# Expert loop of a two-layer block: w_up in whole rows, w_down one item behind, bias rows in fp32r, unused row blocks cleared early

### Which function is being tuned?

```python
def moe(x, w_router, b_router, w_up, b_up, w_down, b_down):
    ...
    logits = (xf @ w_router + b_router).astype(jnp.float32)
    top_v, top_i = lax.top_k(logits, TOP_K)
    w = jax.nn.softmax(top_v, axis=-1)
    ...
    xs = xf[tok]
    h = lax.ragged_dot(xs, w_up, sizes) + b_up[sorted_e]
    g, lin = jnp.split(h, 2, axis=-1)
    g = jnp.minimum(g, SWIGLU_LIMIT)
    lin = jnp.clip(lin, -SWIGLU_LIMIT, SWIGLU_LIMIT)
    act = g * jax.nn.sigmoid(SWIGLU_ALPHA * g) * (lin + 1.0)
    y = lax.ragged_dot(act, w_down, sizes) + b_down[sorted_e]
    y = y * w.reshape(-1)[order][:, None].astype(y.dtype)
    return jax.ops.segment_sum(y, tok, num_segments=n).reshape(B, T, D)
```

### What does the change do?

The loop is shifted: turn i does w_up of item i and then w_down of item i-1. Item 0's w_up stands before the loop, the last item's w_down behind it. A unit of w_up is now 128 whole rows (8 KB each), loaded with one transfer of 1 MB, and it feeds all four up banks. The clamps of the activation (take) run at the end of the turn, the rest (finish) in the next turn. Bias rows are two fp32r parts, loaded by GpSimd, and their matmuls open the accumulation in place of closing it. The blocks of the result that may stay unused are cleared by GpSimd transfers (31 blocks of 512 KB) during a matrix product of the first layer, and no longer in the loop. The diff, without the lines that only rename banks or counts:

```diff
+class After:
+    def __init__(self, last):
+        self.last = last
...
                     self.sp(sp, pairs, pieces, following, unrolled)
+                if meanwhile:
+                    @block.gpsimd
+                    def _(pool):
+                        meanwhile(pool)
...
-        br1, br2 = tb("b_up_rest", [EXPERTS, 2 * D]), tb("b_up_rest2", [EXPERTS, 2 * D])
-        parts = tb("b_up_parts", [EXPERTS, 3, 2 * D], BF16)
+        parts = tb("b_up_parts", [EXPERTS, 2, 2 * D], F32R)
...
-                link(dve.tensor_tensor(br1[:, :], bu[:, :], parts[:, 0, :], ALU.subtract))
-                link(dve.tensor_copy(parts[:, 1, :], br1[:, :]))
-                link(dve.tensor_tensor(br2[:, :], br1[:, :], parts[:, 1, :], ALU.subtract))
-                dve.tensor_copy(parts[:, 2, :], br2[:, :]).then_inc(s["parts_ready"], 1)
+                dve.tensor_tensor(parts[:, 1, :], bu[:, :], parts[:, 0, :].bitcast(F32), ALU.subtract)\
+                   .then_inc(s["parts_ready"], 1)
...
+                link(dve.tensor_copy(total[:, 0:1], line[0:1, 2, EXPERTS - 1:EXPERTS]))
+                link(dve.tensor_scalar(total[:, 1:2], line[0:1, 2, EXPERTS - 1:EXPERTS], -1.0, None, ALU.add))
...
+        nth = lambda i, u: u if i is None else UNITS * i + (u - SPLIT) if not isinstance(i, After) else \
+            UNITS * i.last + (UNITS - SPLIT + u)
+        raw_at = lambda i, u: u % RAW if i is None else (u + 2) % RAW
...
-            def items(eng, body, skipped=None):
+            def items(eng, first, body):
                 n = eng.value_load(total[0:1, 0:1], min_val=1, max_val=ITEMS)
-                with eng.Fori(0, ITEMS) as i:
+                with eng.Fori(first, ITEMS) as i:
                     with eng.If(i < n):
                         body(i)
-                    if skipped:
-                        with eng.Else():
-                            skipped(i)
                     eng.nop()
-                return n
+                return eng.value_load(total[0:1, 1:2], min_val=0, max_val=ITEMS - 1)
...
+                def load(i, u, e, down):
+                    if i is not None or u >= RAW:
+                        held(sp, None, s["split_ready"], nth(i, u) - (RAW - 1))
+                    r = raw_at(i, u)
+                    if down is None:
+                        sp.dma_start(raw[r], w_up[bass.ds(e * D + u * P, P), :]).then_inc(raw_loaded[r], 16)
+                    else:
+                        src = w_down[bass.ds(e * D + down * 2 * P, 2 * P), :].rearrange("(k q) n -> q k n", q=P)
+                        sp.dma_start(raw[r].rearrange("p (k n) -> p k n", k=2), src).then_inc(raw_loaded[r], 16)
                 def body(i):
                     e = sp.value_load(work[0:1, bass.ds(i, 1)], min_val=0, max_val=EXPERTS - 1)
-                    for u in range(UNITS):
-                        held(sp, None, s["split_ready"], UNITS * i + u + 1)
-                        dst = raw[u % RAW].rearrange("p (k n) -> p k n", k=2)
-                        if u < 8:
-                            c, j = u // 4, u % 4
-                            src = w_up[bass.ds(e * D + j * 2 * P, 2 * P), :].rearrange("(k q) (s n) -> q k s n", q=P, s=2)
-                            for k in range(2):
-                                sp.dma_start(dst[:, k, :].rearrange("p (s n) -> p s n", s=2),
-                                             src[:, k, :, c * 512:(c + 1) * 512]).then_inc(raw_loaded[u % RAW], 16)
-                        else:
-                            src = w_down[bass.ds(e * D + (u - 8) * 2 * P, 2 * P), :].rearrange("(k q) n -> q k n", q=P)
-                            for k in range(2):
-                                sp.dma_start(dst[:, k, :], src[:, k, :]).then_inc(raw_loaded[u % RAW], 16)
-                        if u == 0:
-                            held(sp, None, s["up_ready"], 2 * i + 1)
-                            sp.dma_start(biasb[:, :], bias_rows[bass.ds(e * 3, 3), :]).then_inc(s["bias_loaded"], 16)
-                sp.wait_ge(s["counted"], 2)
-                items(sp, body)
+                    before = sp.value_load(work[0:1, bass.ds(i - 1, 1)], min_val=0, max_val=EXPERTS - 1)
+                    for u in range(8):
+                        load(i, u, e, None)
+                    for u in range(8, UNITS):
+                        load(i, u, before, u - 8)
+                sp.wait_ge(s["counted"], 1)
+                e0 = sp.value_load(work[0:1, 0:1], min_val=0, max_val=EXPERTS - 1)
+                for u in range(8):
+                    load(None, u, e0, None)
+                last = items(sp, 1, body)
+                e = sp.value_load(work[0:1, bass.ds(last, 1)], min_val=0, max_val=EXPERTS - 1)
+                for u in range(4):
+                    load(After(last), u, e, u)
...
+                def bias(i):
+                    e = pool.value_load(work[0:1, bass.ds(i, 1)], min_val=0, max_val=EXPERTS - 1)
+                    pool.dma_start(biasb[:, :], bias_rows[bass.ds(e * 2, 2), :]).then_inc(s["bias_loaded"], 16)
                 def body(i):
                     held(pool, carrier, s["xg_turned"], i + 1)
                     gather(i + 1)
+                    held(pool, carrier, s["bias_used"], i + 1)
+                    bias(i + 1)
+                bias(0)
                 gather(0)
-                items(pool, body)
+                items(pool, 0, body)
...
-                def unit(i, u):
-                    held(pe, None, s["split_ready"], RAW + UNITS * i + u + 1)
+                def turn_act(i):
+                    for c in range(2):
+                        held(pe, None, s["act_ready"], 2 * i + c + 1)
+                        for k in range(4):
+                            mm = pe.transpose(bank[6 + c][:, k * P:(k + 1) * P], at[:, (4 * c + k) * P:(4 * c + k + 1) * P], ident[:, :])
+                        mm.then_inc(s["act_turned"], 1)
+                def bias(i):
+                    held(pe, None, s["bias_loaded"], 16 * i + 16)
+                    for h in range(4):
+                        mm = pe.matmul(bank[h][:, :], ones2[:, :], biasb[:, h * 512:(h + 1) * 512], start=True, stop=False)
+                    mm.then_inc(s["bias_used"], 1)
+                def up(i, u):
+                    held(pe, None, s["split_ready"], nth(i, u) + 1)
+                    for h in range(4):
+                        at_ = slice(h * 512, (h + 1) * 512)
+                        mm = three(bank[h][:, :], (xh, xl), u, (uh[:, u % SPLIT, at_], ul[:, u % SPLIT, at_]), False, u == 7)
+                    mm.then_inc(s["unit_used"], 1)
+                def down(i, u, d):
+                    held(pe, None, s["split_ready"], nth(i, u) + 1)
                     for k in range(2):
                         for h in range(2):
                             at_ = slice(k * 1024 + h * 512, k * 1024 + (h + 1) * 512)
-                            ws = (uh[:, u % SPLIT, at_], ul[:, u % SPLIT, at_])
-                            if u < 8:
-                                c, kk = u // 4, 2 * (u % 4) + k
-                                mm = three(bank[2 * c + h][:, :], (xh, xl), kk, ws, kk == 0, False)
-                            else:
-                                kk = 2 * (u - 8) + k
-                                mm = three(bank[6 + h][:, :], (ah, al), kk, ws, kk == 0, kk == KT - 1)
+                            kk = 2 * d + k
+                            mm = three(bank[4 + h][:, :], (ah, al), kk, (uh[:, u % SPLIT, at_], ul[:, u % SPLIT, at_]),
+                                       kk == 0, kk == KT - 1)
                     mm.then_inc(s["unit_used"], 1)
-                def bias(c):
-                    for h in range(2):
-                        mm = pe.matmul(bank[2 * c + h][:, :], ones3[:, :], biasb[:, h * D + c * 512:h * D + (c + 1) * 512],
-                                       start=False, stop=True)
-                    mm.then_inc(s["up_ready"], 1)
                 def body(i):
                     held(pe, None, s["xg_ready"], 2 * i + 2)
-                    for u in range(4):
-                        unit(i, u)
-                    held(pe, None, s["bias_loaded"], 16 * i + 16)
-                    bias(0)
-                    held(pe, None, s["act_ready"], 2 * i + 2)
-                    for u in range(4, 7):
-                        unit(i, u)
-                    turn_act(i, 0)
-                    unit(i, 7)
-                    bias(1)
-                    held(pe, None, s["actT_ready"], 2 * i + 1)
-                    held(pe, None, s["y_kept"], 2 * i + 1)
-                    unit(i, 8)
-                    unit(i, 9)
-                    turn_act(i, 1)
+                    held(pe, None, s["linear_taken"], 2 * i)
+                    bias(i)
+                    up(i, 0)
+                    up(i, 1)
+                    turn_act(i - 1)
+                    for u in range(2, 6):
+                        up(i, u)
+                    held(pe, None, s["actT_ready"], 2 * i)
```

(205 more changed lines are left out.)

49 lines of the change are left out of this document (17 added, 32 removed).

### What does the profiler show before the change?

How to read it: one execution, slowest core, us unless ns; L and a number is a source line. 1 busy time by engine, 2 the same in 40 slices (tenths; PEclk the granted TensorE clock), 3 DMA queues, 4 the chain that set the end, 5 groups by cost and what they waited for, 6 DMA issues and landing times. The chain is left out here.

```text
span 3512.7 us, 40204 instructions
## 1 busy us (share of the span) xinstructions
PE 3022.6 (86%) x12711; PEld 2354.4 (67%) x12711; DVE 1960.7 (56%) x2163; ACT 1615.2 (46%) x1820; POOL 130.6 (4%) x137
## 2 busy tenths in 40 slices
PE   6759687988789889699977399999999999999947
PEld 5548344777678768578766377777777777777725
DVE  2442443223323332333344389889898888898853
ACT  2322322321322222233352277777777777777722
POOL 0000000000000000000000200000000000000010
PEclk9979665999999999655587599999999999999968
DMA  4112000222222222300011399999999999999970
GB/s 152 60 48 96 0 0 0 72 96 72 72 76 100 88 72 61 50 1 0 0 49 40 116 357 340 359 362 349 346 361 358 341 354 353 355 343 359 357 283 24
DMA packets 282912, 607.94 MB, mean 173 GB/s; under 512 B 22391, under 2 KB 47625, under 8 KB 282778
## 3 DMA queue, kind: packets, MB, share of 16 engines
q1 hardware_dynamic: 266778, 554.53, 43.2%
q0 software_dynamic: 9152, 27.30, 2.3%
q10 hardware_dynamic: 6912, 25.17, 1.8%
HBM read 575.54 MB, written 31.36 MB: 173 GB/s over the span
## 5 line engine op out<-in xcount | busy, mean ns | idle before, releaser
L1415 PE MATMUL bank<-unit_high,hT_high 128*128 128x512 f32 x1680 | 681.3, 406 | 49.7 <-DVE hT_low L1497 42.8
L1486 DVE TENSOR_TENSOR unit_low<-weight_ring,unit_high 128x2048 fp32r<-128x2048 f32 x280 | 632.2, 2288 | 137.8 <-ACT unit_high L1532 137.8
L1417 PE MATMUL bank<-unit_high,hT_low 128*128 128x512 f32 x1680 | 666.6, 397 | 0.0
L1416 PE MATMUL bank<-unit_low,hT_high 128*128 128x512 f32 x1680 | 666.2, 397 | 0.0
L172 DVE TENSOR_TENSOR split_low<-weight_ring,split_high 128x2048 fp32r<-128x2048 f32 (+1 forms) x92 | 208.1, 2270 | 674.7 <-ACT split_high L169 674.7
L1532 ACT ACTIVATE unit_high<-weight_ring 128x2048 fp32r<-128x2048 f32 x280 | 520.4, 1907 | 89.5 <-DMA weight_ring<-in_w_up 79.5
L169 ACT ACTIVATE split_high<-weight_ring 128x2048 fp32r<-128x2048 f32 (+1 forms) x92 | 173.7, 1897 | 709.9 <-PE bank L152 678.7
L1415 PEld LDWEIGHTS bank<-unit_high,hT_high 128*128 128x128 f32 x1680 | 316.5, 188 | 160.7 <-DVE unit_low L1486 61.1
L1417 PEld LDWEIGHTS bank<-unit_high,hT_low 128*128 128x128 f32 x1680 | 317.0, 189 | 77.1
L1416 PEld LDWEIGHTS bank<-unit_low,hT_high 128*128 128x128 f32 x1680 | 317.3, 189 | 70.4
L1486 DVE TENSOR_TENSOR unit_low<-raw_units,unit_high 128x2048 fp32r<-128x2048 f32 x140 | 317.3, 2287 | 2.0 <-ACT unit_high L1532 1.3
(11 more groups left out here) (398 smaller groups left out, 4180.2 us busy)
## 6 DMA issues: line engine op xcount, KB each, us to landing
weight_ring<-in_w_up SPq DMA_DIRECT2D x420, 512.0 KB, 7.6
raw_units<-in_w_up SPq DMA_DIRECT2D x140, 512.0 KB, 9.2
weight_ring<-in_w_down SPq DMA_DIRECT2D x140, 512.0 KB, 9.9
raw_units<-in_w_down SPq DMA_DIRECT2D x140, 512.0 KB, 10.3
weight_ring<-in_w_in SPq DMA_DIRECT2D x36, 1024.0 KB, 7.2
expert_out<-expert_rows ACTq DMA_DIRECT2D x36, 512.0 KB, 6.7
weight_ring<-in_w_up SPq DMA_DIRECT2D x16, 1024.0 KB, 6.3
weight_ring<-in_w_down SPq DMA_DIRECT2D x16, 1024.0 KB, 6.3
```

Source lines behind the costliest of these rows:

```text
L1415: pe.matmul(bk, h[:, k, :], wh, start=first, stop=False)
L1416: pe.matmul(bk, h[:, k, :], wl, start=False, stop=False)
L1417: return pe.matmul(bk, l[:, k, :], wh, start=False, stop=last)
L1486: dve.tensor_tensor(ul[:, u % SPLIT, :], raw[u % RAW], uh[:, u % SPLIT, :].bitcast(F32), ALU.subtract)\
```

### How long did it take before?

| | |
|---|---|
| median of 3 executions | 3525.67 us (3520.16 to 3527.14) |
| span of the profiled execution | 3512.7 us |
| PE busy over the span | 3022.6 us (86%) |
| DVE busy over the span | 1960.7 us (56%) |
| ACT busy over the span | 1615.2 us (46%) |
| from 2420 to 3220 us (inside the expert loop): PE, DVE, ACT busy | 769.93, 712.73, 600.49 us of 800 |
| the same stretch: granted PE clock, DMA share, rate | 1.00, 0.94, 352 GB/s |
| 2455 to 2458, ahead of a bias load: DMA share, rate | 0.45, 175 GB/s |
| 2426 to 3200 (20 items): PE weight load of the bias matmuls idle before, by issue | 14.6 us, 40 times |

### What did the forecast say?

The prediction took TensorE, not the weight transfers, to bound the expert loop. Its terms summed as 3525.7 - 49 (turns) - 11 (zeros at the end) + 9 (new bubble) = 3474 us, range 3452 to 3500.

### What happened to the run time?

Run time went down by 1.5%.

The changed kernel took 3475.31 us (median of 4, 3467.37 to 3486.13) against 3526.4 us (3520.16 to 3538.34) before: the ratio is 0.9851, with a 95% interval of 0.9821 to 0.9881. The forecast was 3474 us. The total met it, but its terms did not all do so.

What follows compares the result with a forecast made beforehand.

Steps and rivals of the forecast that it cites:

- TensorE bounds the loop, not the transfers: Expert loop: an item takes 38.55 us, 33.7 of it matmuls; its transfers would take 33.5 us at 408 GB/s.
- Saving per turn, 1.4 us forecast: Expert loop: three filled holes, the first two partly overlapping, save 1.4 us per item, 49 us over 35 items.
- the wait for hT_low: Expert loop: the next item's activations are split while the previous w_down runs, so 25.4 us in 20 items go.
- Loads that start earlier: Expert loop: TensorE's 30.8 us of waiting for unit_low go because the weight loads start earlier.
- One bias group in place of two, 0.4 us: Expert loop: one bias group per item instead of two saves one of two gaps of about 0.4 us.
- The end without blocks of zeros, 11 us: Kernel end: the last result no longer waits for blocks of zeros, cleared in the first layer; about 11 us go.
- Fill and drain, 9 us: Behind the loop: the last w_down stands alone after 12 empty turns and an exposed activation, adding about 9 us.
- Zeros in the first layer and the router, nothing: First layer and routing: 16 MB of zeros meet mostly idle transfers, saved copies lie beside a TensorE wait; together nothing.
- The strongest rival: Expert loop: later-landing 1 MB loads and a nearly full VectorE add 2.5 us per item, giving 3561 us; slower 0.04.
- 35.6 us of work per item: Expert loop: VectorE has about 35.6 us of work per item, so it still fits under the forecast 37.2 us.

### Why was the prediction right in the sum and off in its terms?

The kernel became 1.5% faster (3475.3 against 3526.4 us) because each of 35 turns of the expert loop became 1.83 us shorter, 38.63 to 36.80 us. Of these, 1.67 us are the places where TensorE does transposes. Before, it transposed the second half of the activation and the next item's rows, and then stood idle until the low part of the activation had been subtracted: 3.12 us on average between two weight matmuls, 1.27 us of it bare wait. The first half of the activation cost another stop of 0.61 us. After the change, the subtraction runs while TensorE multiplies the next item's w_up; the same sixteen transposes are two stops of 1.03 us with no wait. The bias groups give another 0.14 us. The ends of the shifted loop gave back 29.7 us.

**TensorE bounds the loop, not the transfers: right.** In the kernel after it is busy for 800 of 800 us, and a turn of 36.80 us is its own work. At 0.96 the DMA share is high, but with the weight loads held back by 11.4 us in every turn of the kernel after, the turn stayed at 36.80 us.

The Trainium skill, "Perfetto Trace Analysis", section "Identifying the Most-Contended Engine", warns that matmul busy time is a poor measure of how close a kernel is to roofline, as matmuls are pipelined. The trace agrees: PE counts as busy for 800 of 800 us, although 144 steps of 0.234 us fill only 33.7 of the 36.80 us of a turn, and weight matmuls are 1.45, 1.03 and 1.03 us apart at three places in it.

**Saving per turn, 1.4 us forecast: 1.83 measured, with a wrong account.** The prediction took the wait for hT_low (the low part of a split operand, 25.4 us in 20 items) as that for the next item's rows, whose split would now run beside w_down. The line is the split of the same item's activation for its w_down; the rows' split is another line and was never waited for in the middle of the loop. The forecast held because the shift covers that wait too, which was luck and not reasoning. Two runs show that this is the wait which counts. With two groups of transposes swapped in the kernel before, so that the wait was less covered, a turn took 0.68 us more (ratio of the whole 1.0066, 1.0041 to 1.0091); 0.44 us of it are the waits themselves, the rest is a fallen clock in four turns. With a wait for the split right behind the transposes in the kernel after, a turn took 42.23 us and the kernel 3662.6 us. The size was low because the transposes and the restart of the stream around them were given no price: on average one stop of 3.12 us and one of 0.61 became two of 1.03.

Part of the old wait was VectorE's own order. In the turn looked at, the high part of the activation was ready 0.77 us before VectorE, busy with a unit of weights, began on the low part. Taking the activation first might have won some of this without shifting the loop; no run tests it.

**Loads that start earlier: wrong.** The prediction let TensorE's 30.8 us for unit_low go with them. These are weight loads of TensorE that wait inside the same stop as the 25.4 us, not a wait of their own: in one turn the weight load waited 1.58 us until 2427.04 and the matmul 1.35 us until 2427.05. The prediction also gave no figure for their overlap: together they are 2.8 us per item, and it took 1.4 for all three savings. With the hold on the loads removed in the kernel before (GpSimd loading the bias rows), a turn went from 38.63 to 38.41 us, and TensorE's waits for unit_low and hT_low were 31.8 and 23.9 us.

**One bias group in place of two, 0.4 us: 0.14 us.** The gap of 0.4 us was read from the idle time of the weight loads, and it is not what a group costs the stream of matmuls. Two groups spanned 0.86 us each from weight matmul to weight matmul, the one fp32r group spans 1.45 us. With the two groups merged in bf16 in the kernel before, the one spanned 1.29 us.

**The end without blocks of zeros, 11 us: right, 12.1 measured.** From the last expert matmul to the next load it is 17.2 us before and 5.1 after.

**Fill and drain, 9 us: mis-sized, 29.7 us.** The prediction saw only the last w_down behind the loop. That part lost 14.0 us: 5.7 us idle, then 4.3 us of wait behind the transposes, then matmuls at half clock. It missed two others. At the start, six loads of 1 MB are issued ahead of the first gather, which is used 9.1 us after its issue, and the first matmul on a unit comes 9.5 us later than before (1.3 us of this is the bias group, which has moved there). And item 0 has no w_down to cover the hand-over to the first turn: 7.8 us, with the slow matmuls behind it. With only two loads ahead of the gather and no empty turns, the start shrank by 6.0 and the end by 3.2 us.

**Zeros in the first layer and the router, nothing: right.** In the stage of the first layer where the blocks are cleared, TensorE's wait for its first split is 44.5 us in both kernels, and the router became 2.4 us shorter.

The sum came out by luck, because -64 in place of -49 and +30 in place of +9 nearly cancel. The strongest rival, a new wait for 1 MB loads in every turn, did not come. Its premise was that a load of 1 MB lands later than two of 512 KB. In the loop the medians of the 1 MB loads are 6.3 to 9.0 us from issue to landing, those of the 512 KB loads before 7.6 to 10.3 us, and TensorE waits for no load. VectorE had more room than the prediction gave it: 35.6 us of work per item was an overestimate, as 712.73 us of 800 are 34.3 us in a turn of 38.55. After the change it was 926 us busy of 1000.

### What carries over to other kernels?

Look up which operand a wait line splits or copies, and what the engine that writes it does just before, before counting what covers it, and count the stops of TensorE from weight matmul to weight matmul, not by idle time alone. Shifting a loop by half an item covers a hand-over in every turn, but price both ends separately: the first and the last item have no neighbour to cover them. Here a burst of prefetches ahead of the small transfers that start the chain cost 6 us.

### What did the runs show of the hardware?

A stop of TensorE costs more than its length when the granted clock falls behind it. In the kernel before, with 1.27 us of wait in each turn on average, the clock stayed at 1.00 (2.4 GHz). In the run with the wait right behind the transposes, 3.28 us in each turn, it fell to 0.50 (1.2 GHz) in all of 27 turns, the mean was 0.94, and a turn grew by 5.4 us, 1.9 of them from the clock. In between, with the two groups of transposes swapped in the kernel before and waits of 1.5 to 2.15 us, it fell in 4 of 29 turns: behind a wait of 2.14 us it did in one turn, behind one of 2.15 us in another it did not. The same fall is in the kernel after at its ends; windows at the hand-over from item 0 to the first turn:

```profile
2060.00:2063.00 3.00, 0.24 (x2) 0.00 (x0) 2.73 (x5) 2.66 (x4) 1.00 (x1) 1.00 0.00 0
2063.00:2066.00 3.00, 1.91 (x4) 1.15 (x4) 2.30 (x3) 2.97 (x3) 0.00 (x0) 0.63 0.47 175
2066.00:2069.00 3.00, 2.15 (x6) 1.62 (x6) 2.84 (x5) 3.00 (x4) 0.55 (x1) 0.50 0.19 41
2069.00:2072.00 3.00, 2.73 (x10) 1.82 (x8) 3.00 (x3) 3.00 (x2) 0.00 (x0) 0.74 0.75 314
```

TensorE had been at full clock until 2060, stood almost idle for 3 us, and got half clock while it worked again. With weight matmuls running from 2067.00, their step was back from 0.43 to 0.234 us at 2070.6. The Trainium skill, "TensorE: Matmul & The Clock Gate", section "What's actually happening", says that the throttled state is the default and that activity releases it. The trace agrees: the clock fell after the idle stretch and rose while matmuls ran.

The granted clock also scatters where nothing was changed. In the attention of the first layer (380 to 600 us) it was 0.55, 0.63 or 0.68 in different profiles, and the router began at 1929 to 1931, 1911 to 1914, or 1902 us, in this order: 29 us of scatter, more than half the effect measured here. Comparing stretches, and not ends, is what made the terms legible.
